# Prompt attention in a decoder step: head order 0, 2, 1, 3, 4, 6, 5, 7, with the logits of two heads issued together

## The edit

A table gives the order of the heads within a query block. With it, steps 2i and 2i+1 have their queries and keys on partitions 0 to 63 and 64 to 127. At every even step TensorE issues the logits of that step and of the next, after a wait for the maxima of both steps before; odd steps issue none. VectorE's code is the same.

```diff
+HEADS = (0, 2, 1, 3, 4, 6, 5, 7)
...
                 def prompt_probs(n):
 
                     if n < 4 * QH:
-                        j, h = n // QH, n % QH
+                        j, h = n // QH, HEADS[n % QH]
...
-                    if n < 4 * QH:
-                        j, h = n // QH, n % QH
-                        q0, g = HD * (h // 2 % 2), 2 * (h // 4) + h % 2
+                    if n < 4 * QH and n % 2 == 0:
                         if n >= 2:
-                            pe.wait_ge(s_a_max, n - 1)
-                        pe.matmul(ps(4 + n % 2)[:, 0:(j + 1) * P], qT[q0:q0 + HD, g, P * j:P * j + P],
-                                  kT2[q0:q0 + HD, h // 4, 0:(j + 1) * P], start=True, stop=True).then_inc(s_a_s, 1)
+                            pe.wait_ge(s_a_max, n)
+                        for i in (n, n + 1):
+                            j, h = i // QH, HEADS[i % QH]
+                            q0, g = HD * (h // 2 % 2), 2 * (h // 4) + h % 2
+                            pe.matmul(ps(4 + i % 2)[:, 0:(j + 1) * P], qT[q0:q0 + HD, g, P * j:P * j + P],
+                                      kT2[q0:q0 + HD, h // 4, 0:(j + 1) * P], start=True, stop=True).then_inc(s_a_s, 1)
                     m = n - AP_LAG
                     if 0 <= m < 4 * QH:
-                        j, h = m // QH, m % QH
+                        j, h = m // QH, HEADS[m % QH]
```

## The computation

```python
def attend_selected(q, kg, vg, valid):
    B, T = q.shape[:2]
    qg = q.reshape(B, T, A_KV_HEADS, A_GROUP, A_HEAD_DIM).astype(jnp.float32)
    s = jnp.einsum('btkgd,btnkd->btkgn', qg, kg.astype(jnp.float32)) * (A_HEAD_DIM ** -0.5)
    s = jnp.where(valid[:, :, None, None, :], s, -jnp.inf)
    p = jax.nn.softmax(s, axis=-1)
    o = jnp.einsum('btkgn,btnkd->btkgd', p, vg.astype(jnp.float32))
    return o.reshape(B, T, A_WIDTH)
```

## The kernel as it stood

| | value |
|---|---|
| median of 3 runs | 1989.02 us (1985.26 to 1992.57) |
| the profiled execution's own time | 1987.02 us |
| its span | 1985.4 us |
| mean granted TensorE clock | 0.943 |
| TensorE matmul busy | 1800.8 us (91%) |
| TensorE weight load busy | 1525.3 us (77%) |
| VectorE busy | 1206.4 us (61%) |
| ScalarE busy | 451.2 us (23%) |
| GpSimd busy | 524.5 us (26%) |

### One profiled run, no edit

The page is one execution under the profiler, slowest core; times in us unless marked ns, Lnnn a source line. Parts: engine busy times, 40 slices in busy tenths (PEclk is TensorE's granted clock), DMA queues, the critical chain, the costliest instruction groups (busy, mean ns, idle before and its releaser), DMA issues. The chain is left out here.

```text
span 1985.4 us, 31387 instructions
## 1 busy us (share of the span) xinstructions
PE 1800.8 (91%) x11947; PEld 1525.3 (77%) x11947; DVE 1206.4 (61%) x2106; ACT 451.2 (23%) x946; POOL 524.5 (26%) x484
## 2 busy tenths in 40 slices
PE   6988899886899999999979878998678999999997
PEld 4755677643599999989957456775447999999997
DVE  5677997479135555555456789866762455555653
ACT  2233224333211000050033232342341200001300
POOL 3544430224421211100046434202345111111000
PEclk9999899687999999999989989996789999999999
DMA  6120410316422222233322122112463122322333
GB/s 209 57 85 15 126 43 1 109 49 210 175 85 86 85 85 86 73 70 88 101 103 94 43 67 74 43 36 74 124 203 131 61 85 87 97 96 77 70 88 118
DMA packets 194951, 179.27 MB, mean 90 GB/s; under 512 B 42502, under 2 KB 168822, under 8 KB 194022
## 3 DMA queue, kind: packets, MB, share of 16 engines
q1 hardware_dynamic: 188646, 160.37, 26.2%
q0 software_dynamic: 6144, 16.79, 2.7%
HBM read 162.94 MB, written 14.18 MB: 89 GB/s over the span
## 5 line engine op out<-in xcount | busy, mean ns | idle before, releaser
L1222 PE MATMUL psum<-x_high,w_split_odd 128*128 128x272 f32 x1408 | 238.5, 289 | 2.3 <-DVE x_low L2103 2.3
L1222 PE MATMUL psum<-x_high,w_split_even 128*128 128x272 f32 x1408 | 237.6, 288 | 0.0
L788 POOL TENSOR_TENSOR rawr<-rawr,pen 128x544 f32<-128x544 f32 x44 | 98.5, 2238 | 467.0 <-ACT rawr L1086 467.0
L1203 PE MATMUL psum<-h_high,w_split_even 128*128 128x272 f32 x1232 | 204.9, 287 | 1.7 <-issue 1.7
L1222 PEld LDWEIGHTS psum<-x_high,w_split_odd 128*128 128x128 f32 x1408 | 199.8, 188 | 3.3 <-issue 3.1
L1222 PEld LDWEIGHTS psum<-x_high,w_split_even 128*128 128x128 f32 x1408 | 199.6, 189 | 0.0
L672 POOL TENSOR_TENSOR ring_low<-ring,h_high 128x512 fp32r<-128x512 f32 (+1 forms) x112 | 196.6, 1755 | 9.0
L1203 PEld LDWEIGHTS psum<-h_high,w_split_even 128*128 128x128 f32 x1232 | 173.4, 188 | 2.6 <-issue 2.5
L2107 DVE TENSOR_TENSOR rawr<-psum,pen 128x544 f32<-128x544 f32 x44 | 31.9, 725 | 228.1 <-PE psum L1222 215.0
L1144 PE MATMUL psum<-h_high,x_high 128*128 128x512 f32 (+1 forms) x336 | 147.1, 438 | 16.9 <-DVE x_low L1684 16.9
L2081 DVE CAST w_split_even<-ring 128x256 fp32r<-128x256 f32 (+1 forms) x198 | 100.7, 509 | 101.4 <-PE psum L1203 77.2
(11 more groups left out here) (389 smaller groups left out, 3545.2 us busy)
## 6 DMA issues: line engine op xcount, KB each, us to landing
ring<-in_w_gate_up_dram SPq DMA_DIRECT2D x44, 1024.0 KB, 6.6
ring<-in_w_in_dram SPq DMA_DIRECT2D x15, 2048.0 KB, 7.8
ring<-in_w_down_dram SPq DMA_DIRECT2D x16, 1408.0 KB, 7.3
ring<-in_w_out_dram SPq DMA_DIRECT2D x4, 2048.0 KB, 9.9
x_spill<-x SPq DMA_DIRECT2D x2, 2176.0 KB, 11.7
x<-x_spill SPq DMA_DIRECT2D x2, 2176.0 KB, 13.6
R<-in_cache_kidx_dram SPq DMA_DIRECT2D x128, 32.0 KB, 1.8
ring<-in_state_C_dram SPq DMA_DIRECT2D x16, 256.0 KB, 4.4
```

The lines of the kernel that those rows point to most:

```text
L788: pool.tensor_tensor(sig(f), sig(f), rstd_ffn.rearrange("p (h t) -> p h t", h=2), ALU.mult).then_inc(s_silu_scaled, 1)
L1203: mm = pe.matmul(out[:, 512 * hf:512 * hf + HALF], down_part(c, w)[:, cols], v[:, HALF * hf:HALF * hf + HALF], start=(k == 0 and q == 0), ...
L1222: mm = pe.matmul(out[:, 512 * hf:512 * hf + HALF], w_part(f, w)[:, k, u, :], v[:, k, HALF * hf:HALF * hf + HALF], start=(k == 0 and q == 0 ...
```

## A guess before measuring

TensorE was taken to set the pace of the attention stage, with VectorE close behind early. About 8 us a layer saved, 16 in all, less 2 us for VectorE: 1989 - 16 + 2 = 1975 us, range 1964 to 1987.

## On the chip

New time over old: 0.9942, so faster.

With the change the kernel takes 1982.26 us (median of 20 runs, 1978.96 to 1986.59) against 1991.73 us for the kernel before in 20 runs beside them (1985.26 to 2005.94). The ratio is 0.9942, with a 95% interval of 0.9926 to 0.9957: 9.5 us faster. The changed kernel came out the same both times; the kernel before did not.

A forecast was written before the change was run, and what follows sets the result against it.

The forecast's parts named there:

- The gain over 0.5%: Whole kernel: the outcome of being faster by over 0.5%, given a chance of 0.65.
- The overlap: Logits of a head pair: second instruction of the first head overlaps first of the second, saving 4.3 us a layer.
- The price of VectorE: First half of the attention stage: VectorE leaves 1 to 1.5 us of 15 free, so 2 us off the gain.
- The fixed cost of entering and leaving the 64-row shape: Logits: one entry and exit saved per pair, 16 pairs at 0.2 to 0.25 us, 3.2 to 4 us a layer.
- time taken off TensorE reaches the end: Prompt attention with convolution tiles: TensorE's saving, about 8 us a layer, shortens the kernel except where VectorE has no room.
- nothing after the stage takes much back: After the attention stage: nothing that follows was expected to take much of the gain back; no size given.
- the new wait for both maxima: Before an even step's logits: waits for both earlier maxima, not the older one; that wait cost 0.8 us so far.

The follow-up runs named there:

- a second comparison: The same change measured again against the kernel before, with nothing else altered: 1982.65 against 1987.24 us, ratio 0.9970.
- VectorE relieved: 12 top-k picks moved from between the maxima to after the mixing inputs' preparation: changed kernel 2014.14 us, kernel before with the same move 2044.30 us.
- a third set of executions: The kernel before, unchanged, run beside the changed kernel with its head order put back to 0..7: 1987.10 against 1988.31 us.

## Review

### Why the prediction was right in its outcome and wrong in two of its terms

The forecast was 1975 us, a gain of 14, in a range of 1964 to 1987; measured were 1982.3 us and a gain of 9.5, and in a second comparison 4.6. The gain over 0.5%, to which the prediction gave 0.65, came in the first comparison (0.58%) and not in the second (0.30%).

**That the forecast came near is in part luck: two errors of like size cancel.** The overlap was forecast 8.6 us too small over both layers. The price of VectorE was forecast as 2 us over both, and by the stretches of the first layer it was about 11, leaving out block 2, whose clock differs: 3.8 us of what TensorE saved in blocks 0 and 1 did not arrive, and 1.6 in block 3.

**The main cause is that two float32 matmuls of 64 rows each, on the two halves of the rows, run at the same time.** A pair of 512 columns takes 1.13 us, one head alone took 1.12 us, and with the pair put back on the same half, by the old head order, it took 1.98 us. That kernel, with everything else of the change kept, took 0.9996 of the time of before (0.9970 to 1.0023), against 0.9942 (0.9926 to 0.9957) with the change. The new order without pairs gave 0.9985 (0.9963 to 1.0008). In one and the same comparison, pairs on two halves in blocks 2 and 3 alone took 1984.2 us, and pairs on one half in all blocks 1988.3. It is the whole times that put the gain on the overlap. By stretches its own share is 1.6 us a layer in block 3 and 0.2 in blocks 0 and 1, and nothing in block 2, at a clock of 0.88 in both (28.45 against 28.37 us). Issuing in pairs saves as much and more there by itself, 1.0 us in block 3 and some 1.7 in block 2 at like clocks. The profile of pairs on one half has most of that given back in the mLSTM memory stage behind it, which took 54.1 and 57.5 us in the two layers against 53.3; whether that belongs to the pairs stays open.

**The overlap, forecast as half of each head, was mis-sized.** The prediction let only the second instruction of the first head overlap the first of the second, 4.3 us a layer, and named 8.6 us for heads that overlap whole. They overlap whole: over both layers the busy time of the logits of 384 and 512 columns fell from 34.0 to 16.3 us, and with the new order alone, where the clock in block 2 was the full one, it was 32.5, twice 16.3. The Trainium skill (TensorE: Matmul & The Clock Gate, "Measured speedup vs the span model") gives a pack of tiles the time of one matmul and some 4 ns per further tile; 1.13 against 1.12 us agrees. The prediction had leaned instead on what the Trainium skill (TensorE: Matmul & The Clock Gate, "What overlaps and what doesn't") says of the order of starts and ends, read as if the two instructions of one head had to start first; the trace shows two of the four starting within 0.01 us, and not to which head each belongs.

**The fixed cost of entering and leaving the 64-row shape was right.** The prediction put it at 0.2 to 0.25 us a pair. Without overlap, a pair of 512 columns on one half takes 1.91 us to the next weight load, against twice 1.05, and block 3 became 1.0 us shorter by its four pairs. With VectorE relieved, the pairs on two halves shortened block 3 by 4.2 us: four pairs at 0.86 us and about 0.2 us each make 4.2. The weight load after the logits still sits idle for 0.76 us until they end, now once per pair. The Trainium skill (TensorEngine Tiling (Array Packing), "Key Properties") says that changing the tiling mode drains the engine; that idle time agrees.

**The step that failed worst is that time taken off TensorE reaches the end, except for 2 us.** In blocks 0 and 1 TensorE's busy time fell from 37.8 to 33.7 us in layer 0, at the same clock, and the stretch went from 39.8 to 39.4: VectorE was busy 35.8 us of it before and 36.4 after. Moving the 12 top-k picks, some 2.5 us each, out of VectorE's work in the stage shows that VectorE kept much of it. The pairs then gain 1.3 and 2.5 us there instead of 0.4, and 4.2 instead of 2.6 in block 3. What still keeps 2 us or more in blocks 0 and 1 then was not tested. The prediction had seen that VectorE had only 1 to 1.5 us of 15 free, and then charged it 2 us in all instead of nearly the whole saving of that half. It had the path only in part, too. It named the new wait for both maxima before the logits, and in blocks 0 and 1 of the first layer that wait is 1.6 us of TensorE. A larger one, 3.4 us, is before the product with the values: TensorE waits there for ScalarE's copy of the transposed probabilities, which comes behind an exponential that waits for a maximum. In block 3, where VectorE is busy only 20.7 of 34.8 us, this second wait is 1.3 of the 1.6 us lost. The waits are a symptom more than a price of the pairs, since pairs in blocks 2 and 3 alone left blocks 0 and 1 at 39.6 and 39.8 us.

**That nothing after the stage takes much back was wrong in the profile.** The mLSTM memory stage went from 53.3 us in both layers to 55.3 and 57.6, with the same instructions and a granted clock down from 0.76 to 0.75 and 0.71. A second profile of the changed kernel had 57.5 us in both layers, and the new head order alone, which gains nothing that can be told, 54.5 and 57.5. So the stage moves without a gain ahead of it, and how much of its growth the change itself causes stays open. Against this stands block 2, where the kernel before had a clock of 0.89 and 30.2 us, and the new order alone 1.00 and 27.1. With pairs in blocks 2 and 3 alone it took 28.45 us at 0.88 in the first layer, and with the whole change 26.75 at 0.94. So of block 2's 3.4 us about half is the pairs and half the clock, and the memory stage gives much or more of it back: the two together changed by -1.5 and +0.8 us.

**The sum by stretches.** Blocks 0, 1 and 3 save 3.0 us a layer, 6.1 in all; block 2 and the memory stage together give 0.7 us more in the first profile of the change and take 1.6 us in the second. That is a gain of 4.5 to 6.8 us up to the end of the second memory stage. It fits the 4.6 us of the second comparison better than the 9.5 us of the first. The changed kernel took 1982.3 and 1982.6 us in the two, the kernel before 1991.7 and 1987.2, and 1987.1 in a third set of executions, so the other 5 us or so lie in the first set of the kernel before; its only profile is of an execution of 1987.0 us, and what made the others longer stays open.

### What to carry to other kernels

Matmuls with 64 contraction rows should be issued in neighbouring pairs whose operands lie on partitions 0 to 63 and 64 to 127: here the second cost nothing, 1.13 us against 1.12, and reordering heads is a cheap way to get there. Before pricing such a gain, take the engine that is second busiest in each stretch: where it leaves 4 of 40 us free, a faster first engine gave 0.4 us. Even where it leaves 14 of 35 us free, as VectorE does in block 3, ask when each of its results comes, and follow it to every wait that hangs on it: the wait for the copy on ScalarE took 1.3 us there. A gain in a stretch whose granted clock differs between the two profiles is not a gain until the same stretch has been seen at the same clock.

### What the runs showed of the hardware

- Two float32 matmuls of 64 rows and 512 columns took 1.13 us together on the two halves of the rows, 1.98 us on one half, and one alone 1.12 us.
- Where the granted clock is low moved with small changes of schedule and repeated in both layers: in block 2 it was 0.89 with the kernel before (30.16 and 30.15 us), 1.00 with the head order alone (27.06 and 27.06), and 0.84 with single issue and the picks moved (31.44 and 31.35). With pairs in blocks 2 and 3 alone the layers differed: 28.45 us at 0.88 and 26.94 at 0.94.
- The same memory stage of one kernel took 55.28 and 57.53 us in two profiles, at 0.75 and 0.71 of the clock.
- A pair of 512 columns on one half of the rows took 1.91 us from its start to the next weight load (328.69 to 330.60), less than two single heads (2 x 1.05). Two weight loads of the pair, at 329.22 and 329.65, ran while its matmuls did (328.69 to 330.67), where the weight load behind a change of shape sat idle for 0.76 us.
